# Four of the fifteen selected-block fetches per sequence and group issued by GpSimd

## The diff under test

Fetches 4, 5, 10 and 11 of every sequence and group are taken from SP and ACT and put into GpSimd's program, with semaphores of their own (`sel_given`), for which PE waits beside `sel_in`. GpSimd issues those of both groups, sequence by sequence; its one piece of arithmetic in this stage, the power, is placed after its fetches for b = 6 and before those for b = 7.

```diff
--- before.py
+++ after.py
@@ -1334,6 +1334,7 @@
                 win_in = [sem("win_in0"), sem("win_in1")]
                 got = [[sem(f"got{i}_{h}") for h in range(2)] for i in range(2)]
                 sel_in = [sem(f"sel_in{i}") for i in range(NB)]
+                sel_given = [sem(f"sel_given{i}") for i in range(NB)]
                 ev = [sem("ev0"), sem("ev1")]
                 yc_ready, mean_c, xc_ready, sqc, var_c, msc, rc, dgcc, rbc, xn, vc, thv, swished = (sem(n) for n in (
                     "yc_ready", "mean_c", "xc_ready", "sqc", "var_c", "msc", "rc", "dgcc", "rbc", "xn", "vc", "thv", "swished"))
@@ -1414,7 +1415,9 @@
                 def sel_cols(t):
                     return t * P if t < 7 else 832
 
-                def gather(e, b, g, mid=None, mid_at=0):
+                GIVEN = (4, 5, 10, 11)
+
+                def gather(e, b, g, mid=None, mid_at=0, skip=(), only=range(15)):
 
                     if b == 0:
                         e.wait_ge(gidx_s, 1)
@@ -1427,9 +1430,11 @@
                     for k in range(count):
                         if mid is not None and k == mid_at:
                             mid()
+                        if k in skip or k not in only:
+                            continue
                         tile, half = (k // 2, k % 2) if k < 13 else (7, k - 13)
                         e.dma_start(sel[half * 64:half * 64 + 64, place[b], tile, :, g * HD:(g + 1) * HD],
-                                    rows_kv[g, bass.ds(start[k], 64)]).then_inc(sel_in[b], 16)
+                                    rows_kv[g, bass.ds(start[k], 64)]).then_inc((sel_given if e is nc.gpsimd else sel_in)[b], 16)
 
                 with nc.Block() as block:
                     @block.sync
@@ -1443,7 +1448,7 @@
                             e.dma_start(win[:, b], A["cache_win"][L:L + 1, b:b + 1].rearrange("l o (p t) k g d -> (l o p) t (k g d)", t=4)).then_inc(win_in[b // 4], 16)
 
                         for b in range(NB):
-                            gather(e, b, 0)
+                            gather(e, b, 0, skip=GIVEN)
                             load_units(e, vl + b + RING, vl + b + RING + 1)
 
                     @block.tensor
@@ -1573,7 +1578,8 @@
                         def ktile(m):
                             b, hh = m // 2, m % 2
                             if hh == 0:
-                                e.wait_ge(sel_in[b], 480)
+                                e.wait_ge(sel_in[b], 352)
+                                e.wait_ge(sel_given[b], 128)
                             if m >= 2:
                                 e.wait_ge(kev, m - 1)
                             for t in range(4 * hh, 4 * hh + 4):
@@ -1657,8 +1663,12 @@
 
                     @block.gpsimd
                     def _(e):
-                        e.wait_ge(msc, 1)
-                        e.tensor_tensor(r_c[:], ms_c[:], minus_half[:], ALU.pow).then_inc(rc, 1)
+                        for b in range(NB):
+                            for g in range(2):
+                                gather(e, b, g, only=GIVEN)
+                            if b == 6:
+                                e.wait_ge(msc, 1)
+                                e.tensor_tensor(r_c[:], ms_c[:], minus_half[:], ALU.pow).then_inc(rc, 1)
 
                     @block.scalar
                     def _(e):
@@ -1692,7 +1702,7 @@
                         exps_in = {3: (0, 6), 5: (1, 6), 7: (2, 6)}
                         for b in range(NB):
                             q, k = exps_in.get(b, (None, 0))
-                            gather(e, b, 1, None if q is None else lambda q=q: exps(q), k)
+                            gather(e, b, 1, None if q is None else lambda q=q: exps(q), k, skip=GIVEN)
                         e.wait_ge(xc_ready, 1)
                         e.activation(sq_c[:], y_c[:], ACT.Square).then_inc(sqc, 1)
                         e.wait_ge(xn, 1)
```

## The computation

```
_, idx = lax.top_k(score, min(N_SEL, ns))
...
kg = ksb[bi, gi, ic]
vg = vsb[bi, gi, ic]
...
logit_s = jnp.einsum('btghd,bgtksd->bghtks', qc, kg).astype(jnp.float32) * scale + bias_s
...
p_sel = masked_softmax(logit_s.reshape(flat), mask_s).reshape(shp)
o_s = jnp.einsum('bghtks,bgtksd->btghd', p_sel.astype(vg.dtype), vg)
```

## Baseline

| what | value |
|---|---|
| median of 3 runs | 3054.17 us (3053.0 to 3057.99) |
| the profiled execution's own time | 3054.2 us |
| its span | 3052.4 us |
| busy, share of the span | PE 89%, DVE 51%, ACT 29%, POOL 9% |
| mean DMA rate | 102 GB/s |
| fetches of selected blocks | 240 by SP, 240 by ACT, 32 KB each |

### One profiled run, no edit

How to read it: one execution, slowest core, us unless ns; L and a number is a source line. 1 busy time by engine, 2 the same in 40 slices (tenths; PEclk the granted TensorE clock), 3 DMA queues, 4 the chain that set the end, 5 groups by cost and what they waited for, 6 DMA issues and landing times. The chain is left out here.

```text
span 3052.4 us, 49946 instructions
## 1 busy us (share of the span) xinstructions
PE 2717.4 (89%) x19400; PEld 2427.4 (80%) x19400; DVE 1554.6 (51%) x3314; ACT 891.1 (29%) x1971; POOL 274.2 (9%) x184
## 2 busy tenths in 40 slices
PE   5988988989899679999989799899898977799997
PEld 3977777867589569999979677678766976799997
DVE  4345666767553344543243466577583343555523
ACT  2123335640023142222221233366101222322221
POOL 1002210000003020000020022000000120300001
PEclk8988998998799779999989799899897988799998
DMA  6332216543243312333333322456243350233331
GB/s 174 92 121 74 72 55 194 173 132 91 69 147 100 127 56 70 91 96 89 93 78 90 115 74 65 131 176 190 74 97 101 104 186 15 62 97 91 89 95 54
DMA packets 486426, 312.86 MB, mean 102 GB/s; under 512 B 111732, under 2 KB 464312, under 8 KB 485664
## 3 DMA queue, kind: packets, MB, share of 16 engines
q1 hardware_dynamic: 449328, 299.70, 33.0%
q10 hardware_dynamic: 36864, 9.98, 1.4%
HBM read 290.37 MB, written 28.07 MB: 104 GB/s over the span
## 5 line engine op out<-in xcount | busy, mean ns | idle before, releaser
L341 PE MATMUL pg<-act_hi,w_lo 128*128 128x260 f32 x2304 | 482.2, 291 | 68.8 <-DVE act_lo L432 45.9
L341 PE MATMUL pg<-act_hi,w_hi 128*128 128x260 f32 x2304 | 475.4, 289 | 0.0
L341 PE MATMUL pg<-act_lo,w_hi 128*128 128x260 f32 x2304 | 474.6, 288 | 0.0
L303 DVE TENSOR_TENSOR w_lo<-w_raw,w_hi 128x1024 fp32r<-128x1024 f32 x218 | 268.6, 1232 | 399.3 <-ACT w_hi L295 399.3
L341 PEld LDWEIGHTS pg<-act_hi,w_lo 128*128 128x128 f32 x2304 | 366.7, 195 | 78.0 <-DVE w_lo L303 35.2
L341 PEld LDWEIGHTS pg<-act_hi,w_hi 128*128 128x128 f32 x2304 | 366.5, 194 | 0.0
L341 PEld LDWEIGHTS pg<-act_lo,w_hi 128*128 128x128 f32 x2304 | 366.1, 194 | 0.0
L295 ACT CAST w_hi<-w_raw 128x1024 fp32r<-128x1024 f32 x218 | 228.3, 1048 | 428.6 <-PE pg L341 352.4
L1388 DVE COPY pair<-pg 64x256 f32<-64x256 f32 x512 | 218.5, 427 | 104.5 <-PE pg L1478 59.9
L1478 PE MATMUL pg<-pair,w 128*128 128x256 f32 x1024 | 265.4, 382 | 0.0
L1388 ACT COPY pair<-pg 64x256 f32<-64x256 f32 x512 | 186.3, 364 | 151.6 <-PE pg L1460 88.7
(11 more groups left out here) (423 smaller groups left out, 4502.3 us busy)
## 6 DMA issues: line engine op xcount, KB each, us to landing
ring<-in_cache_kv SPq DMA_DIRECT2D x496, 128.0 KB, 2.3
w_raw<-in_w_ffn_in SPq DMA_DIRECT2D x88, 512.0 KB, 3.7
w_raw<-in_w_in SPq DMA_DIRECT2D x80, 512.0 KB, 4.0
cmem<-in_cache_mem SPq DMA_DIRECT2D x16, 1024.0 KB, 12.0
w_raw<-in_w_ffn_out SPq DMA_DIRECT2D x32, 512.0 KB, 3.7
gate_scratch<-z SPq DMA_DIRECT2D x32, 260.0 KB, 2.3
G<-gate_scratch SPq DMA_DIRECT2D x32, 260.0 KB, 5.2
win<-in_cache_win SPq DMA_DIRECT2D x16, 512.0 KB, 5.5
```

The source lines that it names most:

```text
L303: e.tensor_tensor(w_lo[:, n % 2, :], w_raw[:, v % RING, :], w_hi[:, n % 2, :].bitcast(F32), ALU.subtract).then_inc(w_ready, 1)
L341: mm = e.matmul(pg[:, ts, h, 0:wd], w[:, wk], x[:, k0 + k, at:at + wd], start=first and k == 0 and n == 0, stop=last and k == kn - 1 and n ...
```

## On the chip

The kernel now needs 0.8% more time.

The kernel with the change takes 3079.5 us (median of 3 runs, 3078.45 to 3080.25) against 3054.17 us. The ratio is 1.008, with a 95% interval of 1.0057 to 1.0103: it is slower by about 25 us. The profiled execution took 3078.45 us.

The account below looks back on a forecast made before the run. PE was taken as the bound through most of the stage, until the last key tile waits for GpSimd's fetches behind the power. Delays of 9 to 12.5 us in two layers gave 18 to 25 us, taken as 23: 3077 us, range 3067 to 3098.

Parts of the forecast that it names:

- Short lists buy nothing for sequences 0 to 6: Block fetches on SP and ACT: shorter lists gain nothing there, as PE idles only 3.4 us in the whole run.
- ACT's shorter last list: End of the stage: two fetches fewer on ACT start the square and PE's variance about 1.5 us earlier per layer.
- The last key tile is 9 us late per layer: Sequence 7's key tile waits for eight GpSimd fetches behind the power, starting near 823.3 instead of 814.14 us.
- the smaller of the two prices: GpSimd's cost per fetch issue: 0.78 us as in SP's list, the other price being 1.2 us.
- An issue by GpSimd might cost 1.2 us with its share of the register loads: GpSimd's fetches behind the power: at 1.2 us per issue, the last key tile's delay is near 12.5 us.
- The 12.5 us of delay: Last sequence's key tile: its delay per layer if one GpSimd issue costs 1.2 us.
- The sum, 18 to 25 us, taken as 23: Whole kernel, two layers: the last key tile's delay of 9 to 12.5 us each adds 18 to 25 us.
- If the last fetches didn't wait behind the power, 3051 us: Strongest way to the other side: without that wait, the 1.5 us gain per layer alone gives 3051 us.

## Review

### Why the prediction was right

The kernel became slower because GpSimd runs its program in order. The power waits for the variance of the convolution branch, which PE (TensorE) reaches just before the last sequence's key tile, and the change put GpSimd's eight fetches for that sequence behind the power. PE then waits for them: 10.41 us idle in the first layer and 10.35 us in the second. Turning only that order round shows it. With GpSimd fetching for the last sequence alone, the kernel took 3055.92 us (the kernel before beside it 3056.69) with the power behind the fetches and 3079.07 us (the kernel before beside it 3059.34) with the power in front: 0.8 us faster against 19.7 us slower. In the traces PE stood idle for 334.5 us of the whole execution with the power behind, 355.1 us with it in front, and 335.0 us in the kernel before.

Point by point, with what was forecast first (key tile 13 is the second of the last sequence but one, tile 14 the first of the last; the variance stands between them):

- **Short lists buy nothing for sequences 0 to 6, because PE sets the pace there.** Right. With GpSimd fetching for these seven alone, the kernel took 3057.27 us against 3056.69, ratio 1.0001 (0.999 to 1.0012). The forecast rested on 3.4 us of PE's idle time that the profile called "issue". That label alone proves little, since it stands over the 10.41 us as well; but the 3.4 us were 18 gaps of 0.2 us on average, too short to hide much.
- **ACT's shorter last list lets the variance start about 1.5 us earlier.** Right in the trace: from key tile 13 to the variance it was 7.39 us before (803.07 to 810.46) and 5.84 us after (806.09 to 811.93) in the first layer, 7.40 and 6.18 us in the second. It can't be seen in the whole time: with the power behind all of GpSimd's fetches the kernel took 3059.86 us, and with GpSimd fetching for the last sequence alone and then running the power 3055.92 us, against 3056.69. The kernel before ran from 3049.3 to 3065.5 us in 29 runs, so a gain of 3 us drowns. Much of that spread goes with TensorE's mean granted clock: the three of these runs at 0.917 took 3063.16 to 3065.5 us, the seven at 0.922 took 3049.3 to 3054.98. The runs with the power behind all fetches had a mean of 0.918, the kernel before 0.920. Read at the same clock (an estimate, from a straight line through the 29 runs), the two kernels are 3.4 and 2.1 us faster than the kernel before, where the tiles gained 3.7 and 3.5. Why the first of them was granted the lower clock is open.
- **The last key tile is 9 us late per layer.** Right, with the smaller of the two prices. Shifted by the 3.02 us that this trace was already late at key tile 13, the power was forecast to start at 816.2 and the tile at 826.3; they started at 816.15 and 826.09. The 10.41 us from the variance's end to the tile are 0.47 to the power, 1.66 for it, 0.45 to the first issue, 2.38 and 2.37 for two lists of four with 1.56 between them, and 1.53 until the last fetch has landed. From tile 13 to tile 14 it took 11.07 us before and 20.00 after, and 11.08 and 20.27 in the second layer: 8.9 and 9.2 us net of the earlier variance. From tile 14 to tile 15 it took 9.16 us, before 9.19: the wait left no further cost behind it.
- **An issue by GpSimd might cost 1.2 us with its share of the register loads.** No row stood behind that figure, and it was not so: eight fetches took 6.76 us, from the power's end to the last issue's, 0.84 us each. The 12.5 us of delay worked out from that didn't come.
- **The sum, 18 to 25 us, taken as 23.** The tiles account for 18.1 us (8.9 and 9.2), which is PE's 18.2 us of idle time more in the profiled execution. The other 6.2 us of its span are busy time of the same matmuls; 4.9 us of the span beyond the tiles is a slower beginning of the two stages, which the repetition of the same kernel did not show. The first measurement gave 25.3 us, the repetition 20.5 us (ratio 1.0072, 1.0054 to 1.009). The changed kernel itself gave nearly the same both times, 3079.5 and 3079.86 us; it is the kernel before that differs, with 3054.17 us in three runs and 3056.69 and 3059.34 in 29 and 11 later ones. Taking 23 rather than 18 brought the forecast closer to the first measurement, but by a price of the issue that isn't there: that closeness is luck.
- **If the last fetches didn't wait behind the power, 3051 us.** Half right: with the power last the loss is gone, but the time was 3059.86 us against 3056.69, so no faster than before.

The Trainium skill, page "PSUM — Partial Sum Buffer", section "Engine vs sequencer instructions", says that the queues of ScalarE, VectorE and GpSimd are strictly first in, first out. The trace agrees for GpSimd: 70.36 us idle in front of the power, with eight fetches ready behind it. ACT shows it as well: its square, whose input was there at 807.60 us (the centring on DVE ended then), began only at 810.81, when ACT's list of fetches had been issued.

### What to carry to other kernels

Before an engine is given transfers, look at what else stands in its program and what that waits for: a transfer behind an instruction that waits on a late result is as late as that result, however early its address is known. Here the fix is the order alone, fetches first and the power last, since those fetches can then be issued 62 us before they are needed (about 753 us against 815 us). And a third queue can pay only where a reader waits for a transfer; here PE set the pace up to the last sequence, and the fetches moved for the seven sequences before it changed nothing that shows. The total time of one kernel scattered by 16 us here, PE's idle time in the traces only by 2 us among kernels with the same order of power and fetches, so the wait is read more sharply there. The gain of 3.7 us with the power last shows in neither, only from tile to tile.

### What the runs showed that was not expected

- GpSimd issues these fetches as fast as the other two: 0.587 us at the median, against 0.599 us by SP and 0.607 us by ACT. The view of DMA issues gives 32 KB, and 2.1, 2.2 and 2.3 us to landing by GpSimd, SP and ACT:

```profile
sel<-in_cache_kv SPq DMA_DIRECT2D x176, 32.0 KB, 2.2
sel<-in_cache_kv ACTq DMA_DIRECT2D x176, 32.0 KB, 2.3
sel<-in_cache_kv POOLq DMA_DIRECT2D x128, 32.0 KB, 2.1
```

  The Trainium skill, page "DMA: Bandwidth & Descriptors", sections "Specifications" and "Issuing engine by pattern", gives about 1 us to the first byte for transfers issued by GpSimd against about 0.6 us by SP or ACT, and calls the latter generally faster. These runs don't show the first byte; from issue to landing the trace shows no such difference.

- These fetches reach the DMA engines in other packets. The two queues of SP and ACT had before:

```profile
q1 hardware_dynamic: 449328, 299.70, 33.0%
q10 hardware_dynamic: 36864, 9.98, 1.4%
```

  After it they have 18432 packets fewer for the 128 fetches that went to GpSimd, 144 for each fetch of 32 KB. GpSimd's queue q0 moved these fetches in 4096 packets, 32 each. What the larger packets are worth no run shows.

- Between two lists GpSimd spends about 1.56 us, more than two issues' time. Nearly all of it is one instruction that loads the 15 block addresses of a sequence and group, of which GpSimd uses four. On SP and ACT it takes 1.38 and 1.46 us at the median. No run took the surplus addresses away.

```profile
L1425 POOLq TENSOR_LOAD <-chosen_i x32: 1495/1520/1709, 689.5 to 2319.1; - x32
L1425 SPq TENSOR_LOAD <-chosen_i x16: 1374/1384/1400, 689.5 to 2288.9; - x16
L1425 ACTq TENSOR_LOAD <-chosen_i x16: 1457/1462/1474, 689.5 to 2289.6; - x16
```

- The start of the stage is uneven by itself: from the choice of blocks to the first key tile it took 31.7 and 32.9 us before, 33.3 and 36.2 us after, and 32.6 and 31.7 us when the same changed kernel was run again. In the first layer the granted clock over 700 to 720 us was 0.65 before and 0.55 after, between the levels of 1.2 GHz (0.50, as over 705 to 710 us in both) and 2.4 GHz; over 680 to 685 us PE had been busy for 3.31 and 2.25 us of the 5. A cost of GpSimd's early fetches was the suspicion; the kernel without them had 33.3 and 33.4 us, so they aren't needed for it.
